# A decoder trunk on 8 cores: the second layer's three weights, issued whole by SyncE or in eight parts each by GpSimd between the gathers

## The chip, the cores and the metric

One Trainium2 chip, the same program on 8 of its cores, each with 64 of the 512 tokens. The metric is device time in microseconds: that of the slowest core in one execution, and the median over executions. There is no exchange between cores.

## The reference

`x` is 512 tokens of 1024 float32. There are two layers. Each is an attention mixer (layer 0: differential attention; layer 1: sliding-window attention of 128 tokens with learned sinks), a residual and a LayerNorm, then a retrieval of experts and again residual and LayerNorm:

```python
def one_block(xb):                                   # per layer
    q = (xb @ w_query).reshape(Tb, 8, 2, 64)
    sc = einsum('thcd,hcnd->thcn', q, sub_keys)      # two halves of 128 keys
    ...                                              # top 16 of each half, top 16 of their 256 sums -> eidx
    g = softmax(top_s)
    u = u_emb[eidx]                                  # 8 heads x 16 experts per token, rows of 1024
    w = g * gelu(einsum('thkd,td->thk', u, xb))
    return einsum('thk,thkd->td', w, v_emb[eidx])
```

So each token reads 128 rows of `u_emb` and 128 of `v_emb`, at addresses that depend on the data. The tables of a layer have 16384 rows each.

## The kernel before

**Work and tiles.** A core computes 192 tokens in layer 0 (its own 64 and the 128 of the window ahead of them) and its 64 own ones in layer 1, in blocks of 32 tokens: `BLOCKS0` = 6 blocks of layer 0 and 2 of layer 1. A block has `STEPS` = 32 steps, so there are 256 steps, counted here as s = 32 m + k. At a step the 128 partitions hold 32 tokens by 4 groups of heads. GpSimd (POOL) gathers one row of 8 KB (an expert's `u` beside its `v`) into each partition, 1.05 MB in all, into one of `RING` = 6 ring slots (line 538). VectorE (DVE) multiplies and sums the `u` half with the repeated tokens (the dot, line 1333), ScalarE (ACT) applies gelu and gate and writes a diagonal of weights (`weigh`, lines 1065 to 1077), and TensorE (PE) multiplies it with the `v` half, accumulating over the block (`sum_experts`, line 742). The last of these frees the ring slot: the gather of step s waits until the sums of step s-6 are done (line 537).

**Before the steps.** The projections of layer 0 (lines 565 to 602) with the weights `da_w`, in 24 tiles of 0.5 MB, loaded by SyncE (SP); then attention and routing of the first blocks.

**Order of the work.** Everything else (attention of later blocks, norms, router projections, top-k) stands between the steps of the gather loop, by the table `BETWEEN` (lines 58 to 165), written out by hand for each of PE, ACT and DVE: at which step which stage follows. Each engine works through its own list in order. Around step 105 the table has for DVE

```python
        101: [("head_moment", 5)], 104: [("route", 4, 0)],
        105: [("head_norm", 5), ("route", 4, 1), ("route", 4, 2), ("route", 4, 3), ("route", 4, 4), ("route", 4, 5)],
        106: [("route", 4, 6)], 107: [("route", 4, 7)], 108: [("moments_first", 5)], 110: [("norm_first", 5)],
```

and for ACT `103: [("route_exp", 4, 0)]`, which waits for a result of DVE's routing, and `105: [copy_out 11, join_mix 5]`. PE has `values` 11 at step 101, `turn_out` 10 and 11 and `mix` 5 at 104 and 105, and the router queries of block 5 (`first_queries`) at 117.

**The loads of the second layer.** Three weights are needed in layer 1: `sw_w` (queries, keys and values; 1024 by 1280, 5.24 MB), `wo1` (output projection, 1024 by 1024, 4.19 MB) and `wq` (router queries, 4.19 MB). A weight lies in 128 partitions by C = 8 chunks; in memory the rows of a partition lie together, 40 KB for `sw_w`, 32 KB for the others. They share their SBUF places with tensors of layer 0, so each load waits: `sw_w` for the last product with `v` of layer 0 (`av0_done`, at PE's step 101), `wo1` and seven small constants for the last first norm of layer 0 (`x0_ready`, DVE's step 110), `wq` for the last router queries of layer 0 (`rq0_tok_done`, PE's step 117). SP issues them, each whole, with one DMA (lines 479 to 488); behind them in SP's list are the gain and shift vectors of later norms, and the keys of layer 1. PE reads `sw_w` first in `keys_values` (line 770) at step 150, `wo1` in `output` (line 853) at 174, `wq` in `route_queries` (line 868) at 181.

**Queues.** DMAs of SP go through the queue q1, those of POOL through q0. Each of the 16 DMA engines serves both.

## Time and profile before

| | us |
|---|---|
| median of 3 executions | 1066.39 (1064.88 to 1070.31) |
| the profiled execution | 1061.54 |
| its span, slowest core (core 1) | 1059.7 |
| spans of the 8 cores | 1034.8 to 1059.7 |
| PE busy | 554.0 (52%) |
| DVE busy | 640.0 (60%) |
| ACT busy | 431.1 (41%) |
| POOL busy | 302.2 (29%), 256 gathers |
| queue q0 (POOL) | 268.45 MB, 74.9% of the 16 DMA engines' span |
| queue q1 (SP) | 43.02 MB, 13.0% |

The execution's time takes in what lies around the span. The profile is of the slowest core. Its steps run from about 175 us to the end. The DMA share is the mean busy share of the core's 16 DMA engines; a DMA instruction's own duration is that of its issue, not of the transfer. The idle time of an engine is put down to what ended it.

### The profile page before, as it was taken

The numbers are of one execution on the slowest core, as the hardware profiler recorded it, in microseconds if no ns is written. First come the engines' busy times: TensorE is split into PE (matmuls) and PEld (weight loads), VectorE is DVE, ScalarE is ACT, GpSimd is POOL, SyncE is SP. The second block draws the span as 40 slices with busy tenths as digits, with TensorE's granted clock in tenths as the row PEclk, the third lists the DMA queues.
The fourth block names the chain that finished last, engine by engine and source line by source line (L and its number), as shares of the span: only waits on it lengthen the run. The fifth ranks groups of instructions, "written<-read, shape, count | busy, mean of one in ns | idle before, by whom it ended". The sixth has DMA issues, their size and how long they took to land.

```text
span 1059.7 us, 13610 instructions; the slowest of 8 cores (1034.8 to 1059.7 us)
## 1 busy us (share of the span) xinstructions
PE 554.0 (52%) x4994; PEld 268.7 (25%) x4994; DVE 640.0 (60%) x1558; ACT 431.1 (41%) x1019; POOL 302.2 (29%) x263
## 2 busy tenths in 40 slices
PE   4898964654446556456333313364466546743332
PEld 3786841222012213113110101012223223310000
DVE  3665126766766786885366116575675696566644
ACT  3774334356236645266413114234344434432232
POOL 0000002333433333233303113434333434333340
PEclk9999985667566556565555655556566666665555
DMA  6459702999999999989997999999999999999994
GB/s 188 133 162 286 224 13 94 322 342 335 316 341 323 321 309 337 330 307 331 310 325 238 327 339 338 336 341 335 333 340 331 328 349 337 328 331 334 342 336 195
DMA packets 45474, 312.33 MB, mean 295 GB/s; under 512 B 5464, under 2 KB 6360, under 8 KB 11488
## 3 DMA queue, kind: packets, MB, share of 16 engines
q0 software_dynamic: 36864, 268.45, 74.9%
q1 hardware_dynamic: 8544, 43.02, 13.0%
q8 instruction: 39, 0.64, 0.2%
q14 instruction: 27, 0.22, 0.1%
HBM read 311.19 MB, written 0.26 MB: 294 GB/s over the span
## 4 chain that ended last, share of the span: by engine, by line
DMA 44%; PE 21%; DVE 18%; ACT 8%; issue 5%; POOL 2%; SPq 0%; DVEq 0%; POOLq 0%; ACTq 0%
DMA ring<-in_pk_uv,ew_eidx 41%; DVE ring L1333 5%; PE accA L742 5%; DMA da_w<-in_da_w 3%; POOL ring L538 2%; ACT ew_by_token L1104 1%; PE cb L656 1%; ACT ew_gelu L1072 1%; PE accB L696 1%; ACT ew_diag L1076 1%; DVE ew_stats L1413 1%; PE cb L863 1%; ACT ew_xrep L1063 1%; PE accA L586 1%; ACT L1072 1%
## 5 line engine op out<-in xcount | busy, mean ns | idle before, releaser
L538 POOL DMA_INDIRECT ring<-in_pk_uv,ew_eidx x256 | 301.4, 1177 | 733.5 <-PE accA L742 515.3
L1333 DVE SCALAR_TENSOR_TENSOR ring<-ring,ew_xrep 128x1024 f32<-128x1024 f32 x256 | 310.5, 1225 | 269.7 <-DMA ring<-in_pk_uv,ew_eidx 268.3
L742 PE MATMUL accA<-ring,ew_diag 128*32 128x256 f32 x2048 | 243.1, 581 | 376.3 <-ACT ew_diag L1076 375.0
L1072 ACT ACTIVATE ew_gelu<-sel,ew_h 128x32 f32<-128x32 f32 x256 | 81.7, 319 | 376.5 <-DVE ring L1333 366.2
L742 PEld LDWEIGHTS accA<-ring,ew_diag 128*32 128x32 f32 x2048 | 56.2, 136 | 540.8 <-ACT ew_diag L1076 476.3
L1076 ACT ACTIVATE ew_diag<-ew_gelu,ew_gates 128x32 f32<-128x32 f32 x256 | 82.3, 321 | 16.9 <-DVE ew_gates L1286 7.6
L1341 DVE TENSOR_TENSOR da_whl<-da_w,da_whl 128x1024 fp32r<-128x1024 f32 x24 | 29.3, 1222 | 24.0 <-ACT da_whl L942 24.0
L942 ACT ACTIVATE da_whl<-da_w 128x1024 fp32r<-128x1024 f32 x24 | 25.4, 1060 | 29.6 <-DMA da_w<-in_da_w 29.2
L1072 ACT ACT_TABLE_LOAD x26 | 33.4, 1283 | 0.5
L575 PE MATMUL accA<-da_xh,da_whl 128*128 128x512 f32 (+1 forms) x64 | 23.0, 360 | 17.8 <-DVE da_xl L1524 14.5
L696 PE MATMUL accB<-ew_wq,ew_xTb 128*32 128x256 f32 x384 | 30.6, 486 | 1.7 <-ACT ew_xTb L1026 1.7
L656 PE MATMUL cb<-da_wo,da_oT 128*32 128x256 f32 x384 | 30.2, 482 | 0.9 <-ACT da_oT L1008 0.9
L1104 ACT ACTIVATE ew_by_token<-cb 32x256 f32<-32x256 f32 x48 | 18.0, 375 | 30.2 <-PE cb L656 15.5
L576 PE MATMUL accA<-da_xl,da_whl 128*128 128x512 f32 (+1 forms) x64 | 22.3, 348 | 0.0
L577 PE MATMUL accA<-da_xh,da_whl 128*128 128x512 f32 (+1 forms) x64 | 22.2, 347 | 0.0
L577 PE MATMUL accB<-da_xh,da_whl 128*128 128x512 f32 (+1 forms) x64 | 21.2, 332 | 0.0
L576 PE MATMUL accB<-da_xl,da_whl 128*128 128x512 f32 (+1 forms) x64 | 21.2, 332 | 0.0
L575 PE MATMUL accB<-da_xh,da_whl 128*128 128x512 f32 (+1 forms) x64 | 21.2, 332 | 0.0
L641 PE MATMUL cb<-da_v,da_ET 128*32 128x128 f32 x352 | 18.9, 380 | 4.2 <-ACT da_ET L980 4.2
L1333 DVE DVE_READ_ACCUMULATOR ring<-ring,ew_xrep 128x1 f32 x256 | 21.0, 82 | 0.0
L616 PE MATMUL cb<-da_rot_k,da_rot_q 64*32 64x512 f32 (+1 forms) x192 | 17.8, 808 | 4.9 <-issue 4.9
L968 ACT ACTIVATE da_E<-cb,da_nmax 128x512 f32<-128x512 f32 (+1 forms) x24 | 15.4, 648 | 9.4 <-DVE da_nmax L1367 9.2
(231 smaller groups left out, 959.1 us busy)
## 6 DMA issues: line engine op xcount, KB each, us to landing
da_w<-in_da_w SPq DMA_DIRECT2D x24, 512.0 KB, 5.0
ew_sw_w<-in_sw_w SPq DMA_DIRECT2D x1, 5120.0 KB, 24.9
da_wo<-in_da_w_o SPq DMA_DIRECT2D x4, 1024.0 KB, 9.8
ring<-in_pk_uv,ew_eidx POOLq DMA_INDIRECT x256, 13.6
ew_wo<-in_sw_w_o SPq DMA_DIRECT2D x1, 4096.0 KB, 39.9
ew_wq<-in_pk_wq SPq DMA_DIRECT2D x1, 4096.0 KB, 29.5
ew_wq<-in_pk_wq SPq DMA_DIRECT2D x1, 3072.0 KB, 13.4
da_x_stage<-in_x_t SPq DMA_DIRECT2D x4, 512.0 KB, 9.3
```

The source lines that it names most:

```text
L538: pool.indirect_dma_start(out=ring[s % RING], out_offset=None, in_=a[f"pk_uv{int(m >= BLOCKS0)}"], in_offset=bass.IndirectOffsetOnAxis(ap= ...
L575: pe.matmul(part, whl[:, slot, 0, cols], xh[:, c, toks], start=(c == 0), stop=False)
L576: pe.matmul(part, whl[:, slot, 0, cols], xl[:, c, toks], start=False, stop=False)
L577: last = pe.matmul(part, whl[:, slot, 1, cols], xh[:, c, toks], start=False, stop=(c == C - 1))
L656: last = pe.matmul(bank[quad], oT0[:, c], wo[:, c, cols], start=(c == 0), stop=(c == HEADS - 1))
L696: last = pe.matmul(accB[quad, 1, 0:D // QUARTERS], xTb[:, c], wq[:, c, cols], start=(c == 0), stop=(c == C - 1))
L742: pe.matmul(accA[quad, m % 2, 0:D // QUARTERS], diag[:, s % 4], ring[s % RING][:, D:][:, cols], start=(k == 0), stop=(k == STEPS - 1)).the ...
L1072: act.activation(spread[:, s % 4], sel[:], ACT.Gelu, scale=h[:, m % 2, at]).then_inc(gelu_done, 1)
L1076: act.activation(diag[:, s % 4], spread[:, s % 4], ACT.Copy, scale=gates[:, m % 2].rearrange("p a b -> p (a b)")[:, at]).then_inc(diag_rea ...
L1104: last = act.activation(by_token[part, cols], bank[quad, 0:D // QUARTERS], ACT.Copy)
L1333: dve.scalar_tensor_tensor(out=u, in0=u, scalar=1.0, in1=xrep[:, b], op0=ALU.mult, op1=ALU.mult, accum_out=h[:, b, k:k + 1]).then_inc(dot_ ...
L1341: dve.tensor_tensor(whl[:, g % SLOTS, 1], w[:, g % W_RING], whl[:, g % SLOTS, 0].bitcast(F32), ALU.subtract).then_inc(wl_ready, 1)
```

## The change

The three DMAs leave SP's list. POOL issues each weight in eight parts, one chunk c of all 128 partitions each, directly behind every second gather: `sw_w` behind gathers 110, 112, ... 124, `wo1` behind 126 to 140, `wq` behind 142 to 156. A part has 128 pieces of 5 KB (`sw_w`) or 4 KB. Ahead of its first part each weight has the wait that SP had. PE waits for all eight parts of a weight. SP's wait for `rq0_tok_done` goes too. The bytes are the same, and no arithmetic changes.

```diff
--- before.py
+++ after.py
@@ -476,16 +476,11 @@
             tiles_read(sp, V0 + 5)
             sp.dma_start(keys[:], a["pk_keys"][0]).then_inc(keys_loaded, 16)
 
-            sp.wait_ge(av0_done, UNITS * BLOCKS0)
-            sp.dma_start(sw_w[:], a["sw_w"]).then_inc(sw_w_loaded, 16)
             sp.wait_ge(x0_ready, BLOCKS0)
             for dst, name in ((rows, "rows"), (cos, "cos_q"), (sin, "sin_q"), (bias, "sw_b"), (sinks, "sw_sinks"),
                               (masks, "mask_1")):
                 sp.dma_start(dst[:], a[name]).then_inc(w1_loaded, 16)
             sp.dma_start(bv[:], a["sw_bv"].partition_broadcast(P)).then_inc(w1_loaded, 16)
-            sp.dma_start(wo1[:], a["sw_w_o"]).then_inc(wo1_loaded, 16)
-            sp.wait_ge(rq0_tok_done, QUARTERS * BLOCKS0)
-            sp.dma_start(wq[:], a["pk_wq"][1]).then_inc(wq1_loaded, 16)
             vectors(norm_of(0, 0))
             vectors(norm_of(1, 0))
             sp.wait_ge(sc_done, QUARTERS * BLOCKS0)
@@ -521,6 +516,23 @@
 
         @block.gpsimd
         def _(pool):
+            def second_layer(s):
+
+
+                for first, dst, name, loaded in ((110, sw_w, "sw_w", sw_w_loaded), (126, wo1, "sw_w_o", wo1_loaded),
+                                                 (142, wq, "pk_wq", wq1_loaded)):
+                    if s == first:
+                        if name == "sw_w":
+                            pool.wait_ge(av0_done, UNITS * BLOCKS0)
+                        elif name == "sw_w_o":
+                            pool.wait_ge(x0_ready, BLOCKS0)
+                        else:
+                            pool.wait_ge(rq0_tok_done, QUARTERS * BLOCKS0)
+                    c, rest = divmod(s - first, 2)
+                    if 0 <= c < C and not rest:
+                        src = a[name][1] if name == "pk_wq" else a[name]
+                        pool.dma_start(dst[:, c], src[:, c]).then_inc(loaded, 16)
+
             for m in range(BLOCKS):
                 for k in range(STEPS):
                     if m == 0 and k == 0:
@@ -539,6 +551,7 @@
                         out=ring[s % RING], out_offset=None, in_=a[f"pk_uv{int(m >= BLOCKS0)}"],
                         in_offset=bass.IndirectOffsetOnAxis(ap=eidx[:, m % 2, k:k + 1], axis=0)
                     ).then_inc(got[s % RING], 16)
+                    second_layer(s)
 
         @block.tensor
         def _(pe):
@@ -771,7 +784,7 @@
 
                 part = slice(0, P) if n == 0 else own_rows[n - 1]
                 pe.wait_ge(xt_out, (1, 2, 4)[n])
-                pe.wait_ge(sw_w_loaded, 16)
+                pe.wait_ge(sw_w_loaded, 16 * C)
                 if n:
                     pe.wait_ge(v_ready, n)
                     pe.wait_ge(k_raw_ready, n)
@@ -853,7 +866,7 @@
             def output(j, half):
 
                 pe.wait_ge(ot_out, j + 1)
-                pe.wait_ge(wo1_loaded, 16)
+                pe.wait_ge(wo1_loaded, 16 * C)
                 if half == 0:
                     for quad, cols in zip(QUAD, QCOLS):
                         pe.matmul(cb[quad, 2, 0:D // QUARTERS], ident[OWN:OWN + 8, OWN + SW_BO:OWN + SW_BO + 1].broadcast_to([8, TB]),
@@ -868,7 +881,7 @@
             def route_queries(j, half):
 
                 pe.wait_ge(xt_out, 3 + 2 * j)
-                pe.wait_ge(wq1_loaded, 16)
+                pe.wait_ge(wq1_loaded, 16 * C)
                 for c in range(4 * half, 4 * half + 4):
                     for quad, cols in zip(QUAD, QCOLS):
                         last = pe.matmul(cb[quad, 2, 0:D // QUARTERS], xTb[:, c], wq[:, c, cols], start=(c == 0),
```

## Rows read from the trace of the kernel before

**Rows 1.** The page of core 1: its first line, DMA share in 40 slices, GB/s.
```profile
span 1059.7 us, 13610 instructions; the slowest of 8 cores (1034.8 to 1059.7 us)
...
DMA  6459702999999999989997999999999999999994
GB/s 188 133 162 286 224 13 94 322 342 335 316 341 323 321 309 337 330 307 331 310 325 238 327 339 338 336 341 335 333 340 331 328 349 337 328 331 334 342 336 195
```

**Rows 2.** The page's part 5: the two groups with the longest waits.
```profile
L538 POOL DMA_INDIRECT ring<-in_pk_uv,ew_eidx x256 | 301.4, 1177 | 733.5 <-PE accA L742 515.3
L1333 DVE SCALAR_TENSOR_TENSOR ring<-ring,ew_xrep 128x1024 f32<-128x1024 f32 x256 | 310.5, 1225 | 269.7 <-DMA ring<-in_pk_uv,ew_eidx 268.3
```

**Rows 3.** Windows of 20 us, core 1; the last three columns: PE's clock, DMA share, GB/s.
```profile
520.00:540.00 20.00, 1.94 (x16) 0.55 (x16) 5.04 (x22) 0.80 (x3) 1.87 (x2) 0.50 0.96 323
540.00:560.00 20.00, 8.42 (x90) 3.52 (x90) 18.97 (x68) 5.26 (x14) 3.45 (x3) 0.67 0.77 273
560.00:580.00 20.00, 7.97 (x64) 2.15 (x64) 13.83 (x28) 6.41 (x19) 8.75 (x8) 0.50 0.86 267
...
600.00:620.00 20.00, 1.08 (x8) 0.20 (x8) 1.24 (x2) 0.64 (x2) 0.94 (x1) 0.50 0.98 341
```

**Rows 4.** Windows of 5 us, core 1, in the empty stretch.
```profile
555.00:560.00 5.00, 0.64 (x8) 0.16 (x8) 4.80 (x13) 2.21 (x4) 1.58 (x1) 0.80 0.10 38
560.00:565.00 5.00, 2.68 (x28) 1.26 (x32) 4.90 (x8) 3.84 (x11) 0.95 (x2) 0.50 0.68 200
565.00:570.00 5.00, 2.04 (x20) 0.28 (x12) 4.83 (x10) 0.64 (x2) 4.19 (x4) 0.50 0.78 233
```

**Rows 5.** Windows, core 5, same stretch.
```profile
540.00:560.00 20.00, 10.60 (x113) 4.46 (x109) 19.36 (x56) 8.02 (x21) 4.77 (x5) 0.71 0.60 204
```

**Rows 6.** Windows, core 4, same stretch.
```profile
540.00:560.00 20.00, 8.60 (x72) 2.30 (x72) 14.76 (x29) 6.46 (x20) 9.96 (x8) 0.59 0.99 364
```

**Rows 7.** Timeline, SP's queue: start, duration, what.
```profile
514.61 0.33 SPq L480 DMA_DIRECT2D ew_sw_w<-in_sw_w  x1
```

**Rows 8.** DMA queues, core 1, 513 to 540 us: packets, MB, share of the engines.
```profile
q1 hardware_dynamic: 144, 5.24, 55.5%
q0 software_dynamic: 497, 3.67, 44.2%
```

**Rows 9.** Timeline, DVE: the dots of steps 105 and 106.
```profile
538.50 1.23 DVE L1333 SCALAR_TENSOR_TENSOR ring<-ring,ew_xrep 128x1024 f32<-128x1024 f32 x1 [11.10 <-DMA ring<-in_pk_uv,ew_eidx]
...
550.05 1.23 DVE L1333 SCALAR_TENSOR_TENSOR ring<-ring,ew_xrep 128x1024 f32<-128x1024 f32 x1
```

**Rows 10.** Timeline, POOL: issue of gathers 110 to 114; in brackets the idle time before.
```profile
545.80 0.94 POOL L538 DMA_INDIRECT ring<-in_pk_uv,ew_eidx  x1 [21.88 <-PE accA L742]
548.21 0.94 POOL L538 DMA_INDIRECT ring<-in_pk_uv,ew_eidx  x1 [1.48 <-PE accA L742]
557.56 1.58 POOL L538 DMA_INDIRECT ring<-in_pk_uv,ew_eidx  x1 [8.41 <-PE accA L742]
563.78 0.95 POOL L538 DMA_INDIRECT ring<-in_pk_uv,ew_eidx  x1 [4.64 <-PE accA L742]
565.00 0.95 POOL L538 DMA_INDIRECT ring<-in_pk_uv,ew_eidx  x1 [0.27 <-issue]
```

**Rows 11.** DMA queues, core 1, 594 to 626 us (wo1 and wq1).
```profile
q1 hardware_dynamic: 399, 7.60, 68.8%
```

**Rows 12.** DMA queues, core 1, 640 to 670 us (the keys beside gathers).
```profile
q0 software_dynamic: 1323, 9.64, 94.1%
q1 hardware_dynamic: 144, 0.52, 5.4%
```

**Rows 13.** DMA queues, core 6, 640 to 670 us (the keys beside gathers).
```profile
q1 hardware_dynamic: 144, 0.52, 4.9%
```

**Rows 14.** DMA queues, core 1, 40 to 60 us (the first layer's weights, no gathers).
```profile
q1 hardware_dynamic: 829, 3.00, 52.9%
```

**Rows 15.** Line 538, all 256: duration min/median/max in ns.
```profile
L538 POOL DMA_INDIRECT ring<-in_pk_uv,ew_eidx x256: 932/940/2173, 174.8 to 1034.6; - x128
```

## The prediction

> **What bounds the kernel now.** First the page's strip: from the sixth slice to the last but one the 16 DMA engines are at 0.9 or above nearly everywhere, while no compute engine is [rows 1]. Then the costliest groups: POOL sat idle 733.5 us ahead of its 256 gathers, mostly until PE had freed a ring slot, and DVE 269.7 us ahead of its 256 dots, nearly all of it until a gather had landed [rows 2]. So the gather stage goes at the rate of the transfers. 256 gathers of 1.05 MB are 268 MB, and the second layer's weights add 13.63 MB (5.24 + 4.19 + 4.19). Time there is bytes by rate plus whatever time the DMA engines stand empty. A transfer moved inside the stage therefore gains nothing by itself; it gains only if it fills an empty stretch, or runs at a better rate.
>
> The windows show one such stretch on the slowest core. The DMA share is 0.77 in 540 to 560 us and 0.86 in 560 to 580: 0.23 x 20 + 0.14 x 20 = 7.4 us empty, against 0.98 in 600 to 620 [rows 3]. In 5 us steps it is 0.10, 0.68 and 0.78 from 555 to 570: 4.5 + 1.6 + 1.1 = 7.2 us [rows 4]. Two other cores show what it depends on: core 5 has 0.60 at 540 to 560, core 4 has 0.99 [rows 5, 6].
>
> What makes it? SP starts the 5 MB of sw_w at 514.61 [rows 7]. In 513 to 540 that load takes 55.5% of the DMA engines' time and the gathers 44.2% [rows 8]; few gathers land, and the dot of step 105 starts at 538.50 after 11.10 us of waiting [rows 9]. It would be easy to say that the bunching of the load leaves the DMA dry afterwards. But the order written out by hand puts five stages of routing and a head norm behind that dot, and the next dot starts at 550.05 [rows 9]. ACT had waited for this routing too (its `route_exp` is planned at step 103). PE gets its weights late, and POOL issues gather 110 at 545.80, 111 at 548.21, 112 only at 557.56, 113 at 563.78, 114 at 565.00 [rows 10]. At 538.50 four gathers were outstanding (106 to 109), and with 110 and 111 the queue is empty at about 555.3. That is a lag of **compute behind step 105**, counted from the landing of gather 105; it is there whether this comes early or late. The load is over before it begins.
>
> **The change part by part.** (a) sw_w no longer stands between gathers 104 and 105. Gather 105 lands some 15 us earlier, and all that follows too; the bytes are only put off. Zero by itself.
>
> (b) The empty stretch. Part 0 now sits behind gather 110, part 1 behind 112, part 2 behind 114. A part of sw_w is 0.655 MB; at 338 GB/s, worked out in (c), it lasts 1.9 us. I take the compute times relative to dot 105 as they are. The first hole, 555.3 to about 559.4 (issue of 112 plus its 1.58 us and the start of its first packets), shrinks from 4.1 us to 2.2. The second, 1.6 us between gather 112 and gather 113, is filled by part 1. The third, 1.1 us, is met by 113, 114 and part 2 in a row; I leave 0.4. Left: 2.6 of 7.2 us. **Term: -4.6 us.** Bounds: 0 (the parts come too late for it) and -8.2 (all 7.4, and the 0.8 of 520 to 540 [rows 3]).
>
> (c) The rate. Before, sw_w took 0.555 x 27 = 15.0 us of all engines for 5.24 MB, 350 GB/s [rows 8]. In 594 to 626 SP's queue moved 7.60 MB in 0.688 x 32 = 22.0 us, 345 GB/s [rows 11], so 24.3 us for 8.39 MB. Together 39.3 us. After, one run of memory is 4 or 5 KB where it was 32 or 40 KB. The nearest rows are the 0.52 MB of keys, in 4 KB runs beside gathers: 5.4% of 30 us on core 1, 321 GB/s [rows 12]; 4.9% on core 6, 354 GB/s [rows 13]. Gathers in the same window ran at 9.64 / (0.941 x 30) = 341 [rows 12]. I take the mean of the two keys rows, 338: 13.63 MB in 40.3 us. **Term: +1.0 us.** Bounds: -0.8 (354) and +8.7, from the first layer's weights in 4 KB runs, 3.00 MB in 0.529 x 20 us, 284 GB/s [rows 14]; those met other cores' loads at the start, not gathers, and are the further row.
>
> (d) POOL issues 24 transfers more. The trace has no plain transfer on POOL; the gathers' issue bounds it, 0.94 to 2.17 us [rows 15]: 23 to 52 us on an engine idle for 733 [rows 2]. Queued behind each part is the next gather. Where it has a free slot already (565.00 came 0.27 us after its predecessor) it starts up to 2.2 us later, and four or more transfers, over 12 us, are then in the queue. In the hole, gather 111 was issued 1.48 us after 110 [rows 10], so it slips by 0.7 us at most, behind a part that covers 1.9. Zero; if the cover is gone, some 1 us.
>
> What a 2.17 us issue may be: the Trainium skill (SBUF — State Buffer, "Who interferes with whom") says that VectorE in a two-port mode locks GpSimd out, which then can't write descriptors, and that issue from SP is immune. This speaks against the move; the spread of 0.94 to 2.17 agrees with it without showing the cause.
>
> (e) The waits. POOL's three new waits stand before parts 110, 126 and 142. POOL reaches them after gather s, thus after PE's sums of step s-6; the values of step 101, the norm at DVE's 110 and the queries at PE's 117 lie before that by the written order (the norm of step 110 against gather 126). Zero. PE's waits rise to all eight parts: the last go behind gathers 124, 140 and 156 and are used at steps 150, 174 and 181, more than a ring of six later. Zero. SP is freed of three loads and a wait, so its four 0.13 MB vectors come some 26 us sooner, and the keys still wait for the scores. Zero.
>
> (f) Fixed cost per transfer. Parts of 0.5 to 0.66 MB take the place of three big ones. The trace shows none beside gathers: 600 to 620 and the keys' window stay full [rows 3, 12]. The Trainium skill (DMA: Bandwidth & Descriptors, "Bandwidth" and the fit above it) asks for 1 MiB or more and gives 2.0 us fixed per transfer; taken as serial that would be 48 us by that page. Overlap in the queue is what the rows show, so the sum has none of it.
>
> **Sum:** -4.6 + 1.0 = -3.6 us. The profiled execution took 1061.5 us for a span of 1059.7 [rows 1], so 1057.9 there; it lay 4.9 us under the median of the runs. Against the median 1066.4 that is **1062.8 us**. About 0.5%, 5.3 us, is what a measurement of this kernel can tell from no change, so I call this no change, with a lean to faster.
>
> **Rivals.**
> - *The whole hole goes.* With 1.9 us of weights for every second gather, a gather's turn grows from 3.1 to 4.1 us, and if parts 0 to 2 cover the hole fully and nothing new opens: -8.2 + 1.0, 1059.2. For it: the slow cores (1, 5) have the hole and core 4 hardly does [rows 5, 6]. Against: part 0 alone faces the first 4.1 us.
> - *The hole stays.* Compute behind step 105 is as slow as it was, and the cores of one chip may share the memory's rate: core 4 ran at 364 GB/s in the very window in which core 5 stood at 204 [rows 5, 6], so a filled hole takes from the neighbour what it gives. Then only (c) is left: 1067.4.
> - *Slower: the short runs.* The place is the 24 parts in the gathers' own queue. At the 284 GB/s of the first layer's weights [rows 14] they cost +8.7; with half of (b) the sum is +6.4, 1072.8. It decides below 13.63 / (39.3 + 4.6 + 5.3) = 277 GB/s with (b) whole, below 284 or so with half of it. For it: the start of the kernel [rows 14], and that no row shows how POOL cuts a plain row. Against: the keys [rows 12, 13].
> - *It doesn't do what it says.* If the parts of one transfer land in a bunch, the trace looks as before, 1066.
>
> **How the numbers follow.** The sum's own case 0.45 (range 1059.5 to 1066; 0.10 of it lies beyond the 5.3 us). The whole hole 0.25, faster. The hole stays 0.14, the same. Slower 0.13. No effect 0.03, the same. Faster 0.35, same 0.52, slower 0.13. The range reaches from 1056 (hole gone and a little more by the better alignment of the neighbours) to 1071 (most of the slower case).
>
> **What would show it.** Right: 24 plain transfers on POOL of 1 to 2 us; SP's queue some 13.6 MB smaller and q0 as much larger; no wait of 20 us or more of POOL near step 105, its dot some 15 us earlier; a stretch with a DMA share well under 0.9 still there behind it, 2 to 3 us deep in place of 7; in the 48 gathers of the parts a share of 0.99 and 335 to 340 GB/s. Wrong: that stretch as deep as before, or gone; a rate under 325 in the parts' stretch; gathers that wait for POOL; a new wait of PE for the weights.

## The result, and the profile after

The changed kernel took **1081.9 us** (median of 9 executions, 1075.7 to 1086.8), against 1070.3 for the kernel before on the same chip: a ratio of **1.0107** (95% interval 1.0076 to 1.0137). The prediction was 1062.8 us, within 1056 to 1071. So the change makes the kernel slower, by 0.5 to 1.1% in the three measurements of it below. Of the 19.1 us between forecast and result, 3.9 lie in the base (1070.3 in place of the 1066.4 that the forecast started from) and 15.2 in the change itself: -3.6 was forecast, +11.6 measured. A ratio compares the fast executions alone, while a median takes in all of them (in a slow execution the cores of one die are slower, at a lower clock), so the two need not agree to the last digit.

The page of the kernel after, slowest core (the row `GB/s` is the strip of 40 slices), with the groups and the issue that answer to [rows 1, 2]. Code lines stand 12 or 13 lower than before.

```profile
span 1081.9 us, 13631 instructions; the slowest of 8 cores (1051.4 to 1081.9 us)
...
GB/s 195 137 133 287 212 21 106 323 328 329 322 331 332 318 310 327 327 313 302 324 252 317 324 337 335 334 338 338 254 332 289 337 337 337 320 331 333 337 327 163
...
q0 software_dynamic: 40320, 282.08, 78.7%
q1 hardware_dynamic: 8112, 29.39, 9.2%
...
L550 POOL DMA_INDIRECT ring<-in_pk_uv,ew_eidx x256 | 294.3, 1150 | 745.1 <-PE accA L755 522.9
L1346 DVE SCALAR_TENSOR_TENSOR ring<-ring,ew_xrep 128x1024 f32<-128x1024 f32 x256 | 310.9, 1224 | 291.0 <-DMA ring<-in_pk_uv,ew_eidx 289.8
...
ew_sw_w<-in_sw_w POOLq DMA_DIRECT2D x8, 640.0 KB
```

The 13.63 MB have changed queues: q1 carries 29.39 MB, q0 282.08. POOL's issue of the gathers costs no more than before (294.3 us, 301.4 [rows 2]); what has grown is DVE's wait for them, 269.7 us [rows 2] to 291.0. The stage still goes at the transfers' rate. In the strip two slices behind the start of the stage stand out, 252 (slice 21, from 541 to 568 us, the hole that was known) and 254 (slice 29, from 757 to 784 us), which has no counterpart before.

The same stretches in the windows of core 1 (busy us and count of instructions by engine, then TensorE's granted clock, DMA share, GB/s), answering to [rows 3, 4]:

```profile
540.00:560.00 20.00, 11.58 (x112) 4.59 (x104) 19.32 (x46) 7.91 (x20) 6.14 (x8) 0.59 0.72 245
560.00:580.00 20.00, 4.33 (x32) 0.81 (x32) 6.08 (x15) 2.57 (x8) 6.21 (x8) 0.50 0.97 296
760.00:780.00 20.00, 10.12 (x96) 5.35 (x100) 15.46 (x30) 8.69 (x21) 6.95 (x7) 0.59 0.75 250
```

The first hole is 0.28 x 20 + 0.03 x 20 = 6.2 us deep (7.4 before), where 2.6 were predicted. The second is 5.0 us. It comes in steps 155 to 165, behind the last part of the weights, and is on all cores (3.1 to 6.0 us); two of them, in the window 760 to 780:

```profile
core 0: us, PE busy (x) PEld busy (x) DVE busy (x) ACT busy (x) POOL busy (x), PEclk, DMA share, GB/s
760.00:780.00 20.00, 11.11 (x110) 6.34 (x114) 16.73 (x33) 9.77 (x26) 6.34 (x6) 0.52 0.78 257
...
core 4: us, PE busy (x) PEld busy (x) DVE busy (x) ACT busy (x) POOL busy (x), PEclk, DMA share, GB/s
760.00:780.00 20.00, 13.77 (x170) 7.75 (x170) 16.47 (x39) 8.97 (x26) 8.05 (x7) 0.76 0.76 231
```

POOL's timeline (start, duration, then in brackets the idle time ahead and its releaser):

```profile
536.59 0.94 POOL L550 DMA_INDIRECT ring<-in_pk_uv,ew_eidx  x1 [5.25 <-PE accA L755]
537.53 0.59 POOL L534 DMA_DIRECT2D ew_sw_w<-in_sw_w  x1
539.01 0.97 POOL L550 DMA_INDIRECT ring<-in_pk_uv,ew_eidx  x1 [0.89 <-PE accA L755]
550.18 0.95 POOL L550 DMA_INDIRECT ring<-in_pk_uv,ew_eidx  x1 [10.20 <-PE accA L755]
551.12 0.58 POOL L534 DMA_DIRECT2D ew_sw_w<-in_sw_w  x1
...
762.37 0.93 POOL L550 DMA_INDIRECT ring<-in_pk_uv,ew_eidx  x1 [1.95 <-PE accA L755]
770.99 1.57 POOL L550 DMA_INDIRECT ring<-in_pk_uv,ew_eidx  x1 [7.69 <-PE accA L755]
```

A part's issue takes 0.58 to 0.59 us. Part 0 follows gather 110 at 537.53, 8.24 us behind the dot of step 105 below. After gather 111, at 539.01, POOL has no slot until 550.18, and the hole opens in between: the four gathers outstanding, 110, 111 and one part don't last. The dots of steps 105 and 106 (before 538.50 and 550.05 [rows 9]):

```profile
529.29 1.22 DVE L1346 SCALAR_TENSOR_TENSOR ring<-ring,ew_xrep 128x1024 f32<-128x1024 f32 x1
...
540.84 1.22 DVE L1346 SCALAR_TENSOR_TENSOR ring<-ring,ew_xrep 128x1024 f32<-128x1024 f32 x1
```

11.55 us apart, both before and after. So far the trace is as predicted on this core; the sizes are not.

**All eight cores.** The page shows one core, so the tables below are worked out from the trace's records of all eight: the start of each dot, and start, duration, size and queue of every DMA packet. Sizes and queues tell the packets of the gathers from those of the weights. "Idle" is the time between two dots in which the 16 DMA engines stood empty, on average over the engines. Means over the cores:

```
                               us from dot  idle in steps      GB/s of the weights' runs
                                95 to 165   105-120  155-165   sw_w      wo1, wq
before                            272.1       5.6      0.3     343       351
before, once more (e13)           270.9       4.9      0.3
after                             282.9       5.4      4.8     312       304
after, once more (e10)            280.6       5.7      4.9     317       307
after, third (e14)                280.2       6.1      5.5     317       307
```

Steps 0 to 95, which the change doesn't reach, took 303.9 us in the first profile of the change and 300.5 and 300.1 in the other two (301.0 before): 2.9 us of the first profile's excess are not the change's. In 95 to 165 it is 280.4 - 271.5 = 8.9 us in the later pairs, 10.8 in the first. Behind step 165 another 1.3 us follow in the later pairs (5.4 in the first).

What the 16 engines did in steps 95 to 165: the time of their packets, summed and divided by 16, in us, as means over cores and profiles ("other" is the keys, vectors and small transfers):

```
                                  time    weights  gathers  other   idle
before, e13                       271.5    39.3     218.6    6.5     7.1
change: e10, e14                  280.4    43.9     217.1    6.5    12.9
parts contiguous: e2, e15         276.2    38.8     221.7    6.8     8.9
contiguous and early: e5, e16     269.1    38.5     220.8    6.4     3.4
whole, sw_w after 106: e7         272.5    38.4     220.2    6.5     7.4
```

So the 8.9 us are: weights +4.6 (the rate), gathers -1.5, and idle time +5.8, of which the new stretch in 155 to 165 is 4.9 and the first hole 0.6. The rate can't be taken as 4.6 us of the stage. On one chip, e14 against e15, contiguous parts took 5.2 us less of the engines' time, and the gathers beside them 5.1 us more; e10 against e12 shows the same, 3.9 less and 4.1 more. In steps 105 to 155 gathers moved at 348 GB/s in e14 and 337 in e15, in steps 0 to 95 at 339 in both. What makes the gathers give and take so isn't shown. In the totals, the two layouts are told apart by idle time alone (12.9 and 8.9).

### The profile page after: what moved, and what is told of

It reads as the page before. It is cut to its first block, busy times and chain, and to the rows that moved or that the text cites. A ratio compares the mean times of both kernels' runs of the same rounds, so it can differ in the third digit from the quotient of the medians.

```text
span 1081.9 us, 13631 instructions; the slowest of 8 cores (1051.4 to 1081.9 us)
## 1 busy us (share of the span) xinstructions
PE 557.9 (52%) x4994; PEld 272.8 (25%) x4994; DVE 640.4 (59%) x1558; ACT 431.5 (40%) x1019; POOL 309.1 (29%) x287
## 3 DMA queue, kind: packets, MB, share of 16 engines
q0 software_dynamic: 40320, 282.08, 78.7%
q1 hardware_dynamic: 8112, 29.39, 9.2%
## 4 chain that ended last, share of the span: by engine, by line
DMA 45%; PE 22%; DVE 17%; ACT 9%; issue 5%; POOL 1%; SPq 0%; POOLq 0%; DVEq 0%; ACTq 0%
DMA ring<-in_pk_uv,ew_eidx 43%; PE accA L755 6%; DVE ring L1346 5%; DMA da_w<-in_da_w 2%; PE cb L669 2%; ACT ew_by_token L1117 2%; ACT ew_gelu L1085 1%; ACT ew_diag L1089 1%; POOL ring L550 1%; DVE ew_stats L1426 1%; PE cb L876 1%; ACT L1085 1%; PE accA L599 1%; PE accB L599 1%; PE accB L601 1%
## 5 line engine op out<-in xcount | busy, mean ns | idle before, releaser
L550 POOL DMA_INDIRECT ring<-in_pk_uv,ew_eidx x256 | 294.3, 1150 | 745.1 <-PE accA L755 522.9
L1346 DVE SCALAR_TENSOR_TENSOR ring<-ring,ew_xrep 128x1024 f32<-128x1024 f32 x256 | 310.9, 1224 | 291.0 <-DMA ring<-in_pk_uv,ew_eidx 289.8
L588 PE MATMUL accA<-da_xh,da_whl 128*128 128x512 f32 (+1 forms) x64 | 24.4, 381 | 16.1 <-DVE da_xl L1537 13.6
L709 PE MATMUL accB<-ew_wq,ew_xTb 128*32 128x256 f32 x384 | 26.6, 435 | 1.5 <-ACT ew_xTb L1039 1.5
L590 PE MATMUL accA<-da_xh,da_whl 128*128 128x512 f32 (+1 forms) x64 | 23.7, 370 | 0.0
```

The lines of the kernel that those rows point to most:

```text
L550: pool.indirect_dma_start(out=ring[s % RING], out_offset=None, in_=a[f"pk_uv{int(m >= BLOCKS0)}"], in_offset=bass.IndirectOffsetOnAxis(ap= ...
L588: pe.matmul(part, whl[:, slot, 0, cols], xh[:, c, toks], start=(c == 0), stop=False)
L590: last = pe.matmul(part, whl[:, slot, 1, cols], xh[:, c, toks], start=False, stop=(c == C - 1))
L709: last = pe.matmul(accB[quad, 1, 0:D // QUARTERS], xTb[:, c], wq[:, c, cols], start=(c == 0), stop=(c == C - 1))
L1346: dve.scalar_tensor_tensor(out=u, in0=u, scalar=1.0, in1=xrep[:, b], op0=ALU.mult, op1=ALU.mult, accum_out=h[:, b, k:k + 1]).then_inc(dot_ ...
```

## The experiments

Each group of four ran on one chip beside the kernel before, and its ratios are to that: e1 to e4 (before 1061.9 us), e5 to e8 (1060.3), e9 to e12 (1064.1), e13 to e16 (1059.3). e1 to e8 ran on one chip, e9 to e12 on another, e13 to e16 on a third. All results stand in one table; the texts behind it refer to it.

```
                                 us      ratio [95% interval]        95-165  idle     idle     sw_w  wo1,wq
                                                                      us     105-120  155-165  GB/s
e1  24 parts, paced, by SP      1069.0  1.0056 [1.0029, 1.0083]      277.4   4.2      1.7      306   315
e2  parts contiguous            1067.1  1.0059 [1.0030, 1.0087]      276.3   6.0      0.6      350   351
e3  whole weights, by POOL      1059.9  0.9969 [0.9946, 0.9991]      269.2   0.9      0.7      341   344
e4  SP's loads cut in eight     1063.8  1.0013 [0.9982, 1.0044]      272.3   0.9      0.4      323   317
e5  contiguous and early        1055.5  0.9971 [0.9936, 1.0006]      269.2   0.9      0.4      354   352
e6  before, sw_w after 104      1051.9  0.9948 [0.9917, 0.9978]      267.7   1.1      0.3
e7  before, sw_w after 106      1058.9  0.9996 [0.9963, 1.0029]      272.5   5.9      0.2
e8  12 parts of two chunks      1060.7  1.0031 [0.9997, 1.0066]      274.0   5.9      1.1      334   342
e9  change, sw_w early          1066.3  1.0027 [1.0004, 1.0051]      275.2   0.5      4.6      318   302
e10 change again                1070.4  1.0053 [1.0035, 1.0072]      280.6   5.7      4.9      317   307
e11 e6, wq after 169            1058.7  0.9953 [0.9927, 0.9979]
e12 parts contiguous, by SP     1065.9  0.9999 [0.9975, 1.0023]      276.3   4.7      0.6      332   346
e13 before again                1058.2  0.9976 [0.9943, 1.0009]      270.9   4.9      0.3
e14 change, third               1068.4  1.0086 [1.0053, 1.0119]      280.2   6.1      5.5      317   307
e15 e2 again                    1064.9  1.0046 [1.0015, 1.0077]      276.0   6.6      0.8      350   356
e16 e5 again                    1056.9  0.9985 [0.9953, 1.0016]      269.0   1.0      0.5
```

**e1, the parts by SP.** The 24 parts as in the change, each after a wait that paces it to the gathers, but in SP's queue.

```diff
+            def paced(first, dst, src, loaded):
+                for c in range(C):
+                    sp.wait_ge(pv_done, sums_done(first + 2 * c - RING + 1))
+                    sp.dma_start(dst[:, c], src[:, c]).then_inc(loaded, 16)
```

> SyncE issues the 24 parts, paced by the same sums as the gathers of the change (a part when gather 110, 112, ... may go), in its own queue q1; the vectors and keys stand between them in its list. GpSimd has only gathers. Theory L (the layout of the parts: runs of 4 or 5 KB, 32 or 40 KB apart, are slower than whole rows and let the 16 DMA engines drift apart): ratio to before 1.006 to 1.013, the parts at 300 to 315 GB/s, and the empty stretch at steps 160 to 165 (4 us more than before) still there. Theory Q (GpSimd's queue: parts in line between the gathers, written by software): 0.995 to 1.003, and no empty stretch at 160 to 165.

1.0056, between the two theories. In q1 the parts can be read apart from the gathers, which have q0 (1.5 MB of keys and vectors go with them). The DMA queues in 570 to 750 us:

```profile
q0 software_dynamic: 6449, 46.96, 76.6%
q1 hardware_dynamic: 4015, 12.14, 22.5%
```

12.14 MB in 0.225 x 180 us are 300 GB/s; the gathers beside them run at 46.96 / (0.766 x 180) = 341, as before [rows 12]. So the slow rate belongs to the parts and goes with them into another queue. The new stretch does so only in part: 1.7 us here, 4.8 to 5.5 with the same parts in POOL's queue.

**e2, contiguous parts, and e12, the same by SP.** The arrays are handed over with the chunk as their first axis, so that a part's 128 runs of 4 or 5 KB lie side by side in memory; in the change they lie 32 or 40 KB apart. Size, number and place of the DMAs stay.

```diff
-                        pool.dma_start(dst[:, c], src[:, c]).then_inc(loaded, 16)
+                        pool.dma_start(dst[:, c], src[c]).then_inc(loaded, 16)
...
+    a["sw_w"] = a["sw_w"].swapaxes(0, 1)
```

> The change as it is, but the three weights lie in memory chunk by chunk, so a part is one contiguous block of 0.5 or 0.66 MB (128 runs of 4 or 5 KB end to end) in place of runs 32 or 40 KB apart. Theory L in the form that the distance of the runs counts: ratio 0.995 to 1.002, parts at 335 GB/s or more. Theory L in the form that the length of a run counts: as the change, 1.008 to 1.013, parts at 300 to 315 GB/s. Theory Q: 1.008 to 1.013 as well.

> e1 (parts issued by SyncE in its own queue, paced by the sums) with the weights contiguous chunk by chunk as in e2. If only the layout and the missing cover count, and the queue does not: parts at 345 to 355 GB/s, idle of 105 to 120 still 4 us or more, ratio 1.001 to 1.006, as e2 within its interval. If GpSimd's queue had a share: 0.997 or less to 1.000.

e12 in the window of e1, the queues again:

```profile
q0 software_dynamic: 6646, 48.39, 79.2%
q1 hardware_dynamic: 3991, 12.02, 19.9%
```

12.02 / (0.199 x 180) = 336 GB/s in place of 300, at the same length of run. By POOL it is 350 and 351, the rate of the whole loads before, and the stretch at 155 to 165 is gone (0.6 us). So **distance, not length, is what makes the parts' rate low**, and the new stretch needs the distance too. Steps 95 to 165 are 4.1 us shorter than in the later profiles of the change (280.4), which is the idle time alone and not the rate besides. e2's ratio missed what either theory expected: it was no better than e1's and lay inside the change's. The ladder on one chip (e14 and e15, 1.0086 and 1.0046) and e12 against e10 (0.9999 and 1.0053) separate the layouts.

**e3, whole weights by POOL.** The three loads as they were, issued by POOL behind gathers 110, 126 and 142.

```diff
-                    if 0 <= c < C and not rest:
-                        pool.dma_start(dst[:, c], src[:, c]).then_inc(loaded, 16)
+                    if s == first:
+                        pool.dma_start(dst[:], src).then_inc(loaded, 16)
```

> GpSimd issues each weight whole, behind gathers 110, 126 and 142, in the queue of the gathers. Theory L: weights at 340 to 350 GB/s, ratio 0.996 to 1.003. Theory Q: the next gathers stand behind 4 or 5 MB, 12 to 15 us each time; ratio 1.005 to 1.015.

0.9969, and both holes gone (0.9 and 0.7 us). Neither POOL as the issuer nor q0 makes the kernel slow by itself. The load of 5.24 MB lies behind gather 110 in one piece and covers the first hole, which a part of 0.66 MB doesn't.

**e4, SP's loads cut in eight,** issued back to back in SP's old place.

```diff
-            sp.dma_start(sw_w[:], a["sw_w"]).then_inc(sw_w_loaded, 16)
+            for c in range(C):
+                sp.dma_start(sw_w[:, c], a["sw_w"][:, c]).then_inc(sw_w_loaded, 16)
```

> The kernel before, but each of the three loads of SyncE is cut into its eight chunks, issued one behind the other at the old place. Only the length of the runs changes. Theory L by its rate term alone (44.4 us for the 13.63 MB in place of 38.7): 5 to 6 us slower, ratio 1.004 to 1.007. If short packets only lose their larger share in the alternation with the gathers' queue: 0.997 to 1.003.

Its queues in 590 to 625 us:

```profile
q0 software_dynamic: 1030, 7.51, 65.9%
q1 hardware_dynamic: 1032, 3.75, 33.8%
```

and those of the kernel before in the same window:

```profile
q1 hardware_dynamic: 424, 8.52, 70.3%
q0 software_dynamic: 427, 3.13, 28.2%
```

Two things are to be seen. The rate falls from 8.52 / (0.703 x 35) = 346 to 3.75 / (0.338 x 35) = 317 GB/s. And the load's share of the engines falls from 70 to 34%: with whole rows of 32 or 40 KB a load takes most of them from the gathers beside it, with 4 KB runs a third. (The cut changes the length of the runs and their distance at once, so this doesn't tell which of them sets the share.) So e4's load of sw_w lasts longer and reaches over the hole on all cores (idle 0.9), which pays for its rate: 1.0013, no change. Beside e3, whose holes are as small, e4 is 0.4% slower (1.0013 and 0.9969); here the rate did cost time, with gathers at 340 GB/s beside it and 339 in e3.

**e7 and e6, only the time of sw_w.** One wait ahead of SP's whole load: after the sums of step 106, or of 104.

```diff
+            sp.wait_ge(pv_done, sums_done(104 + 1))
             sp.dma_start(sw_w[:], a["sw_w"]).then_inc(sw_w_loaded, 16)
```

> As e6, but the load starts when the sums of step 106 are done (some 18 us behind dot 105, when the DMA engines run empty). Theory C: 1 to 2 us of the empty stretch stay, ratio 0.995 to 0.999, somewhat above e6.

> The kernel before with one wait more on SyncE: the whole load of sw_w starts when the sums of step 104 are done (some 7 us behind dot 105) in place of the values of step 101. Theory C: it then lies over the empty stretch on every core; idle of steps 105 to 120 falls from 5.6 (mean) to under 1 us, ratio 0.994 to 0.998. If the later landing of gathers 110 to 112 opens a new stall of the same size: 0.999 to 1.003.

e7 issues the load 20.2 us behind the dot of step 105; SP's issue, that dot, and the window of the hole (three views of core 0):

```profile
543.74 0.33 SPq L481 DMA_DIRECT2D ew_sw_w<-in_sw_w  x1
```

```profile
523.55 1.23 DVE L1334 SCALAR_TENSOR_TENSOR ring<-ring,ew_xrep 128x1024 f32<-128x1024 f32 x1
```

```profile
540.00:545.00 5.00, 1.12 (x12) 0.20 (x8) 4.80 (x13) 3.43 (x7) 0.56 (x1) 0.74 0.01 2
```

The engines stand still for 5 us and then the load comes: too late, and no gain (0.9996). It was expected to leave 1 to 2 us of the hole, and left 5.9. e6 issues it at 526.36, 7.1 us behind the dot at 519.26, and the windows that had the hole are full:

```profile
520.00:540.00 20.00, 8.78 (x90) 3.67 (x90) 19.01 (x69) 5.26 (x14) 4.39 (x4) 0.67 1.00 348
540.00:560.00 20.00, 4.95 (x40) 1.34 (x40) 10.51 (x19) 4.79 (x14) 5.03 (x5) 0.59 0.97 340
560.00:580.00 20.00, 10.61 (x88) 3.91 (x92) 8.26 (x18) 4.67 (x15) 8.52 (x6) 0.50 0.93 320
```

**0.9948** in place of 0.9996: with one wait more than the kernel before, the lowest ratio of all. What it takes is a load that lies over the hole on every core.

**e8, 12 parts of two chunks** behind every fourth gather: runs of 10 and 8 KB, 40 and 32 KB apart.

```diff
-                        pool.dma_start(dst[:, c], src[:, c]).then_inc(loaded, 16)
+                        pool.dma_start(dst[:, 2 * c:2 * c + 2], src[:, 2 * c:2 * c + 2]).then_inc(loaded, 16)
```

> The change with twelve parts of two chunks (runs of 10 or 8 KB at the old distance of 40 or 32 KB), behind every fourth gather. Theory L, that short runs far apart are what is slow: parts at 325 to 345 GB/s, less drift of the engines (dots of steps 150 to 158 start 1 to 3 us behind the landing of most engines, where the change has 6), and with part 0 of 1.3 MB half of the empty stretch covered: ratio 1.001 to 1.006. If the distance alone counts, whatever the length: parts at 300 to 315, ratio 1.007 to 1.012.

334 and 342 GB/s: most of the rate is back, and most of the stretch gone (1.1 us). The runs are longer and the gaps between them shorter, and this run doesn't tell the two apart.

**e5 and e16, contiguous parts with sw_w's behind each of gathers 107 to 114; e9, that alone in the change's layout.**

```diff
-                for first, ... in ((110, sw_w, "sw_w", sw_w_loaded), ...
+                for first, ... in ((107, sw_w, "sw_w", sw_w_loaded), ...
-                    c, rest = divmod(s - first, 2)
+                    c, rest = divmod(s - first, 1 if name == "sw_w" else 2)
```

> As e2 (parts contiguous in memory, GpSimd's queue), but the eight parts of sw_w stand behind each of the gathers 107 to 114 in place of every second one from 110. So 5 parts (3.3 MB, 9.8 us of transfers) are in the queue before gather 112 can be issued, where there was one. Theory C (what is lost beside the rate is cover: with the parts from 110 on nothing but 1.9 us of weights stands against the 5 us in which the DMA engines are empty behind step 105 on all eight cores, while the whole load of before lay over that stretch on some of the cores): idle of steps 105 to 120 falls from 6.0 to 1 us or less, ratio to before 0.993 to 0.999. Against it, theory S (24 transfers more in line cost time each, wherever they stand): ratio as e2, 1.003 to 1.009.

> The change with the weights in memory as it has them (runs 32 or 40 KB apart), but the parts of sw_w behind each of the gathers 107 to 114. Theory: the two causes add up. Cover takes off what it took from e2 to e5 (0.9 points, 9 us); the slow, drifting runs stay: idle of steps 105 to 120 at 1 us or less, idle of 160 to 165 at 3 to 4 us, ratio 1.001 to 1.005. If cover was all of it: 0.995 to 0.999, as e5.

The first hole goes in both (0.9 and 0.5 us), the second only with the contiguous layout (0.4 against 4.6): two separate causes. e10 is the change on e9's chip:

> The change itself, unaltered, on the chip of this call, so that e9 has its partner beside it. Ratio 1.007 to 1.014; idle of steps 160 to 165 at 4 us and of 105 to 120 at 5 to 6 us, mean over the cores, and the dots of steps 150 to 158 start 5 to 7 us behind the landing of most engines, as in the first profile.

The change came out at 1.0053 here, below the 1.007 expected; e9's 1.0027 beside it is the gain of the cover alone, 0.26% where 0.9 was expected. e11 puts the load of `wq`, in e6, after the sums of step 169, where a small stretch (1.6 to 2.0 us in steps 175 to 180) was left:

> e6 with the load of wq moved too: from step 117 to the sums of step 170, so that it lies over the empty stretch of steps 175 to 180 (1.6 to 2.0 us, mean over the cores, in every kernel so far). By theory C that stretch goes to 0.5 us or less: ratio 0.992 to 0.996. If wq is late for its use at step 181, PE waits for it there and the ratio is 0.997 or more.

0.9953, no better than e6. The stretch is 1.2 us there, where 0.5 or less was expected, so it was hardly filled.

**The ladder on one chip, e13 to e16.**

> The kernel before, unaltered. Ratio 0.997 to 1.003. If its first profile was typical: idle of steps 105 to 120 of 4 to 6 us, mean over the cores, with some cores at 1 to 3 and others at 7 to 9; steps 104 to 165 in 239 to 243 us (240.9).

> The change itself. Ratio 1.005 to 1.011; steps 104 to 165 in 250 to 253 us, idle of steps 155 to 165 4.5 to 5 us.

> e2 beside the change on one chip. Layout theory: parts at 350 in place of 305 to 315 GB/s takes 5 us off, the stretch at 155 to 165 another 4, so 0.3 to 0.9 points below e14; steps 104 to 165 in 245 to 247 us. If the layout does not count, within 0.2 points of e14.

> e5 beside e15 on one chip. Cover theory: idle of steps 105 to 120 from 5 or 6 us to under 1, and 0.3 to 0.9 points below e15 (e5 against e2 had 0.9 across chips, e9 against e10 0.26 on one chip); below before, at 0.995 to 0.999.

The change 1.0086, its parts contiguous 1.0046, and also early 0.9985; the kernel before once more 0.9976. So the layout gives about 0.4% (1.0086 - 1.0046, 4 us) and the cover 0.6% (1.0046 - 0.9985, 6.5 us), each uncertain by some 0.4. The second step is not a share of the change's excess over before: the kernel before has a hole of 4.9 to 5.6 us itself, and e16 fills it. With the hole left as it is, e15 still lies 0.5% above the kernel before. That is the rest of the excess, and it is open. e7 shows it best: full rate and a hole of 5.9 us as in e2, no new stretch, but whole loads, and it is at 0.9996 where e2, on the same chip, is at 1.0059. With the hole filled, e5's contiguous parts are likewise above e6's whole loads in one group, 0.9971 to 0.9948.

## Why the prediction was wrong

Three steps failed: **(b)**, by which the parts were to take 4.6 us off the hole, where it stayed as deep (+0.6); **(a)**, "Zero by itself", where moving the whole load uncovered the hole on half of the cores; and the size of **(c)**, +4.6 for +1.0. A fourth cost, the new stretch of 4.9 us, stood in none.

**(b) and (a): the hole, the largest miss.** The compute behind step 105 was predicted right: dots 105 and 106 are 11.55 us apart in both kernels on core 1, and the hole stays. What it was worth was read from the slowest core alone. The records of all cores, before; times relative to the dot of step 105:

```
core                       0     1     2     3     4     5     6     7
load of sw_w ends, us     6.9  -0.4   0.0   5.0  17.0  -0.3  -0.4  16.3
idle in 105-120           3.3   8.2   9.6   4.8   1.2   8.9   8.1   0.5
e13: load ends           17.1   5.6  -0.7  16.5   0.2   7.4   4.8  -1.5
e13: idle                 2.0   4.1   9.4   0.5   7.9   1.1   4.4   9.8
after: idle               5.2   6.8   4.3   5.2   5.9   4.6   6.0   5.1
```

Where the load is over at the dot, 8 to 10 us are empty; where it ends 5 to 7 us behind it, 1 to 5; at 16 or more, 0.5 to 2. So the whole load **was the cover of the hole on half of the cores**, and step (a), "Zero by itself", took that cover away. "The load is over before it begins" was true of core 1, and not of core 4, whose 0.99 against core 5's 0.60 [rows 5, 6] the prediction read as a sign of what the hole depends on, and then as shared memory, without looking where its load ended. The parts do cover something on core 1 (8.2 to 6.8, -1.4 us for the term's -4.6) and on the three others whose load had ended at the dot; the four covered ones lost as much, so on average over the cores it is nothing (5.6 and 4.9 to 5.4, 5.7 and 6.1). The bound "0 (the parts come too late for it)" was the value: part 0 stands behind gather 110, and part 1 behind 112, which itself is issued (550.18 on core 1) only when the first and larger piece of the hole is nearly over. e3, e5, e6 and e16 show what filling it on all cores gives: 4 to 5 us of idle time.

A rival is that a hole costs more when all cores have it at once. Before, the holes came at different times, and core 4 moved 364 GB/s while core 5 had 204 [rows 5, 6]; with the change every core has its hole behind the same step, and no neighbour is there to use the rate. e7 tests this: its holes are 4.0 to 8.2 us deep on all eight cores, with whole loads, and its ratio is 0.9996 (0.9963 to 1.0029). So holes at once are not what makes e2 and e15 slower than before. Filling the hole gave 4 to 8 us for 5 us of idle time: e9 is 4.1 us below e10, e6 6.9 below e7, e16 7.9 below e15. The intervals are too wide to say that it is worth more than its depth.

**(c): the rate, mis-sized.** Predicted +1.0 us, from 338 GB/s; measured 304 to 317, so +4.6 in the later profiles and +5.1 in the first, inside the bound of +8.7. As time of the stage even this is uncertain, since the gathers beside the slow parts ran faster (the table of the engines' time above). The rows of the keys [rows 12, 13] were taken as the nearest because of their 4 KB runs beside gathers. But the keys lie side by side in memory, and e2 and e12 show that such runs move at the full rate or near it (350 and 351 GB/s, 332 and 346); the distance of 32 to 40 KB was in the diff and in no row, and the bound of +8.7 held it only by luck. The sign that was named for it, a rate under 325 in the parts' stretch, was too blunt: the weights are a fifth of the bytes there, and in 580 to 750 us the cores moved 327 to 335 GB/s against 335 to 340 before. One sum of the rival is off as well: with half of (b) the rate that decides is 13.63 / (39.3 + 2.3 + 5.3) = 291 GB/s, not 284. The Trainium skill (DMA: Bandwidth & Descriptors, "Latency and other measured facts") has a row on the distance between partitions for copies within HBM, from 512 KB up, where 4 KB of padding restored the full rate, and advises to pad or to lay tiles out contiguously. The runs here show a loss of some 10% at 32 and 40 KB, and agree with the advice (350 and more when contiguous).

**The new stretch, seen by no step.** +4.5 us at steps 155 to 165 in the first profile, +4.9 in the later ones. The records show how it builds up. Each transfer ends with 16 small completion packets (4096 packets of 4 bytes for the 256 gathers of the kernel before), read here as one of each engine, and its dot starts after the last. The table has by how much a dot starts later than the moment at which as many completions had come as all transfers up to its own have, whichever engines sent them: small while the engines are level, larger as they drift apart (us, mean of four dots and eight cores):

```
steps        120-123   132-135   144-147   152-155   155-165, idle
before         0.7       0.9       0.6       0.5       0.3
change         1.9       3.0       5.1       6.4       4.8
e1             1.0       1.8       3.2       3.0       1.7
e2             1.6       1.7       1.7       1.9       0.6
e8             1.6       1.8       1.8       1.9       1.1
e12            0.5       0.6       1.0       1.1       0.6
e4             1.0       1.6       1.3       0.5       0.4
```

By this reading some engine falls behind the others while the parts run, by up to two gathers' time. A ring of six slots can't hold that and the compute's own delays. At step 159 a block ends: DVE waits 4.57 us for ACT's copy of the block's sums (`ew_by_token`), adds them up and takes the moments of the norm, and meanwhile most engines run out of gathers. In the timeline above POOL issues at 762.37 and next at 770.99, and DVE's list there has:

```profile
758.39 1.22 DVE L1346 SCALAR_TENSOR_TENSOR ring<-ring,ew_xrep 128x1024 f32<-128x1024 f32 x1 [1.30 <-DMA ring<-in_pk_uv,ew_eidx]
...
764.19 1.21 DVE L1420 SCALAR_TENSOR_TENSOR ew_xB<-ew_xB,ew_by_token 32x1024 f32<-32x1024 f32 x1 [4.57 <-ACT ew_by_token L1117]
...
767.09 1.22 DVE L1346 SCALAR_TENSOR_TENSOR ring<-ring,ew_xrep 128x1024 f32<-128x1024 f32 x1
768.24 1.22 DVE L1346 SCALAR_TENSOR_TENSOR ring<-ring,ew_xrep 128x1024 f32<-128x1024 f32 x1
769.39 1.22 DVE L1346 SCALAR_TENSOR_TENSOR ring<-ring,ew_xrep 128x1024 f32<-128x1024 f32 x1
770.53 1.22 DVE L1346 SCALAR_TENSOR_TENSOR ring<-ring,ew_xrep 128x1024 f32<-128x1024 f32 x1
```

From dot 159 to dot 160 pass 8.7 us, of them 4.57 this wait and 2.9 the work behind it; then four dots follow back to back that wait for nothing. The kernel before has the same 8.7 us at the same step, and its outstanding gathers carry it across (idle 0.3). Its DVE and its window there, core 1:

```profile
745.85 1.23 DVE L1333 SCALAR_TENSOR_TENSOR ring<-ring,ew_xrep 128x1024 f32<-128x1024 f32 x1 [1.94 <-DMA ring<-in_pk_uv,ew_eidx]
...
751.65 1.21 DVE L1407 SCALAR_TENSOR_TENSOR ew_xB<-ew_xB,ew_by_token 32x1024 f32<-32x1024 f32 x1 [4.57 <-ACT ew_by_token L1104]
...
754.55 1.23 DVE L1333 SCALAR_TENSOR_TENSOR ring<-ring,ew_xrep 128x1024 f32<-128x1024 f32 x1
```

```profile
740.00:760.00 20.00, 6.78 (x50) 1.69 (x50) 11.03 (x24) 10.69 (x23) 6.40 (x6) 0.50 0.99 329
```

The Trainium skill says that nothing orders DMAs across the 16 engines (DMA: Bandwidth & Descriptors, "Two DMAs through the same engine are not ordered"); here the lag comes to 6.4 us. The stretch goes with the layout (e2, e8, e12 against e1 and the change), and is largest where the distant runs stand between the gathers in POOL's queue; back to back in SP's queue (e4) they leave a lag of 1.6 us at most. Which engine falls behind, and why the parts' distance does it, isn't shown: the trace's packets don't name their engine.

**(d) and (e) right, (f) in the main.** 24 issues of 0.58 to 0.59 us, under the bound of 0.94 to 2.17, on an engine that is idle for 745 us; no wait of PE for a weight; SP's queue smaller by 43.02 - 29.39 = 13.63 MB; and of a fixed cost near 2 us per transfer (48 us in all) nothing is to be seen. But contiguous parts at the full rate still came out 0.2 to 0.6% slower than whole loads (e5 to e6, e2 to e7), 2 to 7 us over 24 transfers. The wait of more than 20 us ahead of POOL is gone (10.20 us is the longest shown above), the dot of step 105 came 9.2 us earlier, not 15.

**The sum,** in its own terms, steps 95 to 165 in the later pairs: hole +0.6 for -4.6, rate +4.6 for +1.0, new stretch +4.9 for nothing, and -1.5 for the faster gathers, which was no term. That is +8.6 for -3.6, where the traces show +8.9. The rival "the hole stays" and the rival "the short runs" came true together, and the second was priced with half of (b). Neither had a price for the stretch.

**What stays open.** The change's size differs from chip to chip, 1.0053, 1.0086 and 1.0107, more than the intervals allow; the whole ladder ran on one chip only. With the parts contiguous, e12 (SP, 0.9999) was below e2 and e15 (POOL, 1.0059 and 1.0046), but on other chips, so a small cost of POOL's queue isn't excluded; with whole loads (e3) there is none. And what 24 contiguous parts cost against three whole loads at the same depth of hole (e2 and e15 against e7) has no cause yet: 1.5 us of the 3.7 in steps 95 to 165 is idle time, 1.5 the gathers', the rest other transfers.

## What to carry to other kernels

- A large load beside a chain of gathers may be the cover of a hole behind it. Before it is moved, read for every core where it ends against the compute that makes the hole; the slowest core alone showed here a case in which it covered nothing.
- To cut a load into parts, cut it in memory too: parts whose runs lie side by side kept the full rate (350 GB/s), parts with runs 32 to 40 KB apart lost 10%, and in the gathers' queue they let the dots fall 6.4 us behind until a ring of six ran dry. That stretch, 4.9 us, was the dearer of the two: the gathers beside the slow parts made good much of the rate.
- To fill an empty stretch, look for the moment, not for pieces: one wait that starts the whole 5 MB some 7 us behind the dot of step 105 gave 0.9948, where 24 well spread parts gave 1.005 to 1.011.

## What the runs showed of the hardware that was not expected

- Short runs of memory were not slow by their length: 4 and 5 KB side by side moved at 350 to 356 GB/s in q0, as fast as runs of 32 KB (351), and at 304 to 317 when 32 or 40 KB apart.
- Within some 45 gathers dots came to lag 6.4 us behind the completions of the same number of transfers (0.5 before); read as 16 engines that drift apart, of which a transfer needs the slowest.
- Gathers beside slower parts ran faster: 348 GB/s beside runs 32 or 40 KB apart (e14), 337 beside contiguous ones (e15), 339 in both ahead of the parts.
- How two queues share the engines differed with the form of the load: with rows of 32 KB a load took 70% of the engines' time beside the gathers, with 4 KB runs 32 KB apart 34%.
- A plain transfer of 128 runs costs POOL 0.58 us to issue, an indirect one 0.94 and more.
